# Value rows 32 places earlier in the gather order, with 14 row buffers split 9 and 5 in the second pass

## The diff under test

- The value rows of tile 0 follow the dot rows of tile 1 at a distance of 8 in place of 40 (`SKEW`), and `groups_by` lets TensorE take the groups correspondingly earlier. The coefficients of tile 0 are made earlier for it.
- Two more row buffers are freed from other data (20 to 22). While dot rows and value rows alternate, dot rows have 9 buffers in place of 6 (base and spare), and value rows 5 in place of 6.
- Room for them: coefficients are spread in chunks of 16 tokens in place of 32, so that `wide` is half as large; the gate's tanh is written to `z` itself; several buffers move.
- The output projection of the sample rows puts its eight matmuls on four groups of 32 output rows and adds the four parts with one more matmul each.
- The per-layer-embedding steps behind the passes stand at other groups.

```diff
-SKEW = 40
+SKEW = 8
+CHUNK = 16
+N_CHUNKS = P // CHUNK
...
+                if (n, h, q) == (1, 0, 0):
+                    steps += [("coef", 0, 0, 0)]
                 if later < 16:
                     steps += [("top", later // 8, later % 8, q)]
             if (n, h) == (0, 7):
                 steps += [("index_t", 0, 0, 0), ("gates", 0, 0, 0)]
-            if (n, h) == (1, 1):
-                steps += [("coef", 0, 0, 0)]
...
-    groups = max(0, (dots - SKEW + 6) // 4) + max(0, mark - MARK_GELU[1]) * RATE // 2
-    return min(groups, 32 if mark <= MARK_COEF[1] else 64)
+    groups = max(0, (dots - SKEW) // 4) + max(0, mark - MARK_GELU[1]) * RATE // 2
+    return min(groups, 32 + 2 * max(0, mark - MARK_COEF[1]))
 
 
 IN_PASS = groups_by(N_MARKS - 1)
-EARLY = max(0, 4 * (IN_PASS - 32) + 4)
+EARLY = max(0, 4 * (IN_PASS - 32) + 8)
 MARK_KEPT = next((mark for mark in range(N_MARKS) if groups_by(mark - 1) >= 32), N_MARKS)
-CHUNK_MARK = [next((mark for mark in range(N_MARKS) if groups_by(mark - 1) >= 8 * place - 8), N_MARKS) for place in range(8)]
-CHUNK_MARK[4:] = [max(mark, MARK_COEF[1]) for mark in CHUNK_MARK[4:]]
+CHUNK_MARK = [next((mark for mark in range(N_MARKS) if groups_by(mark - 1) >= (place - 1) * CHUNK // 4), N_MARKS)
+              for place in range(2 * N_CHUNKS)]
+CHUNK_MARK[N_CHUNKS:] = [max(mark, MARK_COEF[1]) for mark in CHUNK_MARK[N_CHUNKS:]]
+LEFT = 64 - IN_PASS
...
-BASE_U, BASE_V, SPARE, LATE_U, LATE_V = (0, 1, 2, 3, 8, 9), (4, 5, 6, 7), (10, 11), (12, 13, 14, 15), (16, 17, 18, 19)
-N_ROWS = 20
+BASE_U, BASE_V, SPARE, LATE_U, LATE_V = (0, 1, 2, 3, 8, 9), (4, 5, 6, 7, 21), (10, 11, 20), (12, 13, 14, 15), (16, 17, 18, 19)
+N_ROWS = 22
...
-            allowed = BASE_U + (SPARE if at < first_v else LATE_U if at >= first_late else ())
+            allowed = BASE_U + (SPARE if at <= last_u else LATE_U if at >= first_late else ())
             if lent <= at < first_v:
                 allowed += BASE_V
         else:
-            allowed = BASE_V + SPARE + (LATE_V if at >= first_late else BASE_U if at > last_u else ())
+            allowed = BASE_V + (SPARE if at > last_u else ()) + (LATE_V if at >= first_late else BASE_U if at > last_u else ())
...
-    ffn_row = m.at(W + 9504, 1024)
+    ffn_row = [m.at(W + 9504, 1024), m.at(0, 1024)]
...
-    row_buf = ring + [m.c(C_EXPAND, 1024), m.c(C_EXPAND + 1024, 1024), m.attT_flat[0][:, 0:1024], m.c(C_SEL, 1024)] + late
+    row_buf = ring + [m.c(C_EXPAND, 1024), m.c(C_EXPAND + 1024, 1024), m.attT_flat[0][:, 0:1024], m.c(C_SEL, 1024)] + late + \
+        [m.at(R + 11328, 1024), m.at(16832, 1024)]
     slots = [m.slot[0], m.slot[1], m.at(R + 4096, 4096)]
...
-    wide = [m.at(R + 10240 + 1056 * i, 1056) for i in range(2)]
+    wide = [m.at(R + 10240 + 544 * i, 544) for i in range(2)]
...
+                    if b == 21:
+                        pool.wait_ge(w["merge_rows"], 2)
+                elif b == 20:
+                    pool.wait_ge(a["s_score"], 1)
...
-                nc.scalar.activation(z_tanh, bank[unit % 2][:, :], ACT.Tanh, scale=0.5).then_inc(a["z_tanh"], 1)
+                if 4 * p + j:
...
-                place = 4 * n + i
+                place = N_CHUNKS * n + i
                 if place >= 2:
-                    last = V_PLACE[n, 32 * i - 33] if i >= 2 else V_PLACE[n - 1, 32 * i + 95]
+                    last = V_PLACE[n, CHUNK * (i - 1) - 1] if i >= 2 else V_PLACE[n - 1, P + CHUNK * (i - 1) - 1]
                     act.wait_ge(a["v_used"], last + 1)
                 else:
                     act.wait_ge(a["index_columns"], 1)
-                src = coef_t.rearrange("p (j q) -> p q j", j=4)[:, 8 * i:8 * i + 8]
-                dst = wide[place % 2][:, 31:1055:32].rearrange("p (q j) -> p q j", j=4)
+                src = coef_t.rearrange("p (j q) -> p q j", j=4)[:, 4 * i:4 * i + 4]
+                dst = wide[place % 2][:, 31:543:32].rearrange("p (q j) -> p q j", j=4)
...
-                nc.vector.scalar_tensor_tensor(z[:, t], z_tanh, 1.0, bank[unit % 2][:, :], ALU.add,
+                nc.vector.scalar_tensor_tensor(z[:, t], z[:, t], 1.0, bank[unit % 2][:, :], ALU.add,
...
+            def sample_out(j, u):
+
+                w, out = next_unit((0, "out", j), u)
+                for k in range(8):
+                    at = 32 * (k % 4)
+                    last = nc.tensor.matmul(out[at:at + 32, :], merged[:, k, 0:32], w[:, 512 * k:512 * k + 512],
+                                            start=(k < 4), stop=(k >= 4), skip_group_check=True)
+                last.then_inc(a["proj_ready"], 1)
...
                 for j in range(2):
-                    for t in range(T + (p == 0)):
-                        w, out = next_unit((p, "out", j), t)
-                        r, cols = (N_S, slice(0, N_S)) if t == T else (P, tile_cols(t))
+                    if p == 0 and j:
+                        sample_out(j, 0)
+                    for t in range(T):
+                        w, out = next_unit((p, "out", j), t + (p == 0 and j == 1))
                         for k in range(8):
-                            last = nc.tensor.matmul(out[0:r, :], merged[:, k, cols], w[:, 512 * k:512 * k + 512],
-                                                    start=(k == 0), stop=(k == 7))
+                            last = nc.tensor.matmul(out[:, :], merged[:, k, tile_cols(t)],
+                                                    w[:, 512 * k:512 * k + 512], start=(k == 0), stop=(k == 7))
                         last.then_inc(a["proj_ready"], 1)
                         if p:
                             beside(MERGE_MARK + 20 + 2 * j + t)
+                        elif j:
+                            pe.wait_ge(a["part_kept"], 5 + t)
+                            nc.tensor.matmul(bank[2 + t][0:N_S, :], m.sum8, zs_part, start=True, stop=True).then_inc(
+                                a["part_sum"], 1)
+                    if p == 0 and j == 0:
+                        sample_out(j, T)
...
-                if group % 8 == 0:
-                    pe.wait_ge(a["chunk_ready"], 4 * n + group // 8 + 1)
+                if group % 4 == 0:
+                    pe.wait_ge(a["chunk_ready"], N_CHUNKS * n + group // 4 + 1)
...
-                if group == IN_PASS - 32 + 5:
+                if group == 31 - 2 * LEFT // 3:
                     ple_turn(0)
-                if group == IN_PASS - 32 + 10:
+                if group == 31 - 3 * LEFT // 8:
                     ple_products(0)
-                if group == 28:
+                if group == 29:
```

More of the change, by code:

```diff
@@ L1205, in mixer_and_peer @@
     x = m.at(5184, 2048).rearrange("p (n d) -> p n d", n=T)
-    W = 7296
+    W = 7232
     xpad = [m.at(W + 1036 * i, 1036).rearrange("p (c t) -> p c t", c=4) for i in range(2)]
@@ L1210, in mixer_and_peer @@
     tanh = m.at(W + 4184, 1056).rearrange("p (c t) -> p c t", c=4)
[L1211 to L1219, removed]
+    rows = m.at(W + 5240, 768).rearrange("p (k c) -> p k c", k=T)
+    xdt = m.at(W + 6008, 512).rearrange("p (k e c) -> p k e c", k=T, e=4)
+    xdt_end = m.at(W + 6520, 512).rearrange("p (k e c) -> p k e c", k=T, e=4)
+    z = m.at(W + 7032, 1024).rearrange("p (k c) -> p k c", k=T)
+    decay = [m.at(W + 8056 + 512 * i, 512).rearrange("p (e t) -> p e t", e=4) for i in range(2)]
+    off = m.at(W + 9080, 256)
+    cb_kept = m.c(C_RES)
+    h_out = m.at(W + 9336, 256).rearrange("p (c n) -> p c n", c=2)
     gates = m.at(W, 16 * WX).rearrange("p (c t) -> p c t", t=WX)
@@ L1236, in mixer_and_peer @@
     x_row = [m.at(12288 + 1024 * i, 1024) for i in range(2)]
[L1237 to L1241, removed]
+    p_cols = [t.rearrange("p (k t) -> p k t", k=2) for t in (m.at(14336, 256), m.c(C_CAUSAL, 256))]
+    end_row = m.at(14592, 1024)
+    hx_s8 = m.at(15616, 1024)
+    s_row = m.at(15616, 1024, N_S)
+    coef_w = m.at(16640, 64).rearrange("p (k b) -> p k b", k=N_US)
     R = 17856
@@ L1322, in mixer_and_peer @@
                  "tap_ready", "pad_ready", "tails", "conv_ready",
-                 "tanh_ready", "xc_ready", "z_tanh", "z_ready", "zs_part", "zs_kept", "zs_sum", "zs_tanh", "zs_ready",
+                 "tanh_ready", "xc_ready", "z_tanh", "z_used", "zs_part", "part_kept", "part_sum", "zs_tanh", "zs_ready",
                  "turn_ready", "turn_free", "xdt_ready", "acs_ready",
@@ L1328, in mixer_and_peer @@
                  "squares", "inverse", "roots", "scaled", "ys_steps", "ys_sum", "ys_root",
-                 "y_turned", "y_columns", "gates", "merged", "x_in", "xs_in", "x_ready", "x_spilled", "row_in", "keys_in",
+                 "y_turned", "y_columns", "gates", "merged", "x_in", "x_ready", "x_spilled", "row_and_keys_in",
                  "ffn_square", "ffn_inverse", "ffn_root", "ffn_scaled", "ffn_turned", "ffn_columns", "score_ready",
@@ L1364, in _ @@
                             sp.wait_ge(a["h_stored"], 16 * G)
-                        sp.dma_start(ffn_row, ins["norm_rows"][0].partition_broadcast(P)).then_inc(a["row_in"], 16)
```

(87 more changed lines are left out.)

## The computation

```python
def peer(h, w_peer_q, peer_keys1, peer_keys2, peer_u, peer_v):
    ...
    gate = jax.nn.softmax(sc, axis=-1)
    ...
    def block_fn(args):
        xb, eb, gb = args
        u = peer_u[eb]
        act = jax.nn.gelu(jnp.einsum('thkd,td->thk', u, xb, preferred_element_type=jnp.float32))
        return jnp.einsum('thk,thkd->td', (gb * act).astype(xb.dtype), peer_v[eb])
```

## Where the time went without the edit

| | before |
|---|---|
| median of 3 runs | 2743.21 us |
| profiled execution, its own time | 2743.03 us |
| its span | 2741.2 us |
| granted TensorE clock, mean | 0.821 |
| TensorE busy | 1922.0 us (70%) |
| VectorE busy | 1472.6 us (54%) |
| GpSimd busy | 1175.6 us (43%) |
| HBM traffic | 286 GB/s over the span |

### One profiled run, no edit

The page is one execution under the profiler, slowest core; times in us unless marked ns, Lnnn a source line. Parts: engine busy times, 40 slices in busy tenths (PEclk is TensorE's granted clock), DMA queues, the critical chain, the costliest instruction groups (busy, mean ns, idle before and its releaser), DMA issues.

```text
span 2741.2 us, 24229 instructions
## 1 busy us (share of the span) xinstructions
PE 1922.0 (70%) x8502; PEld 1146.5 (42%) x8502; DVE 1472.6 (54%) x3330; ACT 481.0 (18%) x1274; POOL 1175.6 (43%) x1179
## 2 busy tenths in 40 slices
PE   7997999989989987488765765997124234434676
PEld 3444776668665556466533443554001001100212
DVE  3344367751148778579866443023698976653001
ACT  1123155531021223133311100011000100001011
POOL 2101011100015344334355565546476777677672
PEclk9897799989999995689977887998557566756998
DMA  6535246544349777757577998999999999999994
GB/s 239 195 139 195 100 171 213 193 157 156 138 173 359 255 275 254 284 186 249 208 288 287 362 348 325 407 402 361 372 406 410 409 409 409 369 409 407 394 399 169
DMA packets 189864, 786.89 MB, mean 287 GB/s; under 512 B 22160, under 2 KB 26576, under 8 KB 178480
## 3 DMA queue, kind: packets, MB, share of 16 engines
q0 software_dynamic: 161152, 588.44, 57.2%
q1 hardware_dynamic: 17424, 174.24, 16.6%
q10 hardware_dynamic: 11168, 22.66, 2.2%
HBM read 757.67 MB, written 27.59 MB: 286 GB/s over the span
## 4 chain that ended last, share of the span: by engine, by line
PE 37%; DVE 17%; DMA 14%; POOL 11%; issue 6%; ACT 3%; ACTq 0%; POOLq 0%; DVEq 0%
PE bank L2550 15%; POOL mem L1469 11%; DMA mem<-in_peer_v,mem 9%; DVE mem L2354 7%; PE bank L2801 5%; PE bank L780 4%; DMA mem<-in_peer_u,mem 4%; PE bank L2570 3%; PE bank L2721 2%; PE pair L2847 2%; DVE mem L2004 1%; PE pair L2627 1%; PE bank L831 1%; PE bank L798 1%; PE bank L2847 1%
## 5 line engine op out<-in xcount | busy, mean ns | idle before, releaser
L1469 POOL DMA_INDIRECT mem<-in_peer_u,mem x520 | 576.8, 1109 | 729.1 <-DVE mem L2354 377.9
L2801 PE MATMUL bank<-mem 128*32 128x512 f32 x2048 | 354.1, 830 | 604.5 <-DMA mem<-in_peer_v,mem 603.0
L1469 POOL DMA_INDIRECT mem<-in_peer_v,mem x520 | 513.3, 987 | 277.2 <-issue 140.6
L2550 PE MATMUL bank<-mem 128*128 128x264 f32 (+1 forms) x2688 | 619.5, 391 | 17.9 <-DVE mem L2022 16.0
L2550 PEld LDWEIGHTS bank<-mem 128*128 128x128 f32 x2688 | 519.3, 195 | 127.9 <-issue 28.0
L2801 PEld LDWEIGHTS bank<-mem 128*32 128x32 f32 x2048 | 75.4, 135 | 837.6 <-issue 833.2
L2354 DVE CUSTOM_DVE_ANT_0 mem<-mem,pair 128x1024 f32<-128x1024 f32 x256 | 302.4, 1217 | 169.3 <-DMA mem<-in_peer_u,mem 132.6
L2354 DVE CUSTOM_DVE_ANT_1 mem<-mem 128x1024 f32<-128x1024 f32 x256 | 301.2, 1221 | 84.1 <-DMA mem<-in_peer_u,mem 81.4
L780 PE MATMUL bank<-mem 128*128 128x512 f32 x576 | 269.9, 627 | 2.0 <-DVE mem L666 1.0
L780 PEld LDWEIGHTS bank<-mem 128*128 128x128 f32 x576 | 115.6, 205 | 146.0 <-issue 145.0
L2570 PE MATMUL bank<-mem 128*128 128x512 f32 x256 | 114.9, 602 | 0.0
(11 more groups left out here) (333 smaller groups left out, 2182.3 us busy)
## 6 DMA issues: line engine op xcount, KB each, us to landing
mem<-in_stream SPq DMA_DIRECT2D x74, 2048.0 KB, 8.7
mem<-in_peer_u,mem POOLq DMA_INDIRECT x520, 8.5
mem<-in_peer_v,mem POOLq DMA_INDIRECT x520, 10.0
mem<-in_cache POOLq DMA_DIRECT2D x32, 256.0 KB, 4.8
mem<-in_state_ssm POOLq DMA_DIRECT2D x16, 512.0 KB, 5.5
mem<-bc_spill POOLq DMA_DIRECT2D x8, 1024.0 KB, 5.4
out_ssm_sample<-mem POOLq DMA_DIRECT2D x16, 512.0 KB, 5.0
out_kv<-mem ACTq DMA_DIRECT2D x9, 512.0 KB, 10.3
```

The costliest lines, as they stand in the source:

```text
L1469: nc.gpsimd.indirect_dma_start(buf, None, ins[table], bass.IndirectOffsetOnAxis(idx, 0)).then_inc(arrived, 16)
L2550: last = nc.tensor.matmul(out[:, cols], w[:, width * k + P * t:width * k + P * t + P], src[:, k, cols], start=(k == 0), stop=(k == n_k - 1))
L2801: last = nc.tensor.matmul(acc[half][32 * j:32 * j + 32, :], wide[(group // 8) % 2][:, at:at + 32], row_buf[ROWS["v", i][0]][:, 512 * half: ...
```

## Measured

New time over old: 1.0213, so slower.

| | before | after |
|---|---|---|
| median | 2741.47 us (4 runs) | 2800.11 us (2796.34 to 2805.95, 4 runs) |
| ratio to before | | 1.0213, 95% interval 1.0193 to 1.0233 |
| span of the profiled execution | 2741.2 us | 2796.2 us |
| granted TensorE clock, mean | 0.821 | 0.815 |
| TensorE / VectorE / GpSimd busy | 1922.0 / 1472.6 / 1175.6 us | 1918.2 / 1472.8 / 1154.3 us |

The change made the kernel slower by 2.1%, some 59 us. No engine has more work; the same rows are moved and used, at another time.

A forecast was written before the change was run, and what follows sets the result against it. The prediction took row transfers to bound the kernel from about 1700 us on, with slack in the DMA engines earlier. It summed 2743 - 41 + 18 - 5 = 2715 us, range 2682 to 2752 us.

The forecast's parts named there:

- What bounds the end: From about 1700 us on, row transfers bound the kernel: DMA engines full at 409 GB/s, 1.28 us a gather.
- 32 value gathers earlier, 41 us: 32 more value gathers ahead of tile 1's last dot row shorten the full stretch by 41 us, if pass 1 keeps its length.
- Nine dot buffers give back half of what seven more groups cost, 18 us stay: In pass 1, seven more TensorE groups cost 35 us; nine dot buffers free VectorE's dots from the loop, leaving 18 us.
- The loop as the strongest way to the other side: Fewer value buffers lengthen each of 30 groups by 2 us; pass 1 grows 60 us, giving 2757 us; any slowdown over 0.5%: 0.17.
- The sample rows' shorter projection, 5 us in pass 0: In pass 0, the shorter output projection of the sample rows gains 5 us, by the prediction's own estimate.

## Review

### Why the prediction was wrong

The prediction was 2715 us, faster; measured were 2800.11 us, slower by 2.1%.

**The main cause.** In the stretch where GpSimd alternates dot rows and value rows, the change leaves value rows five buffers. TensorE takes value rows in groups of four. So one row of the next group can be fetched ahead, and the other three only once a group is done: three value gathers and the dot gathers between them are issued in a row, the last lands, and the next group starts, 16.9 us after the one before in a typical turn, where the kernel before took 12.9 us. GpSimd issues all gathers in one fixed order, so the dot rows stop with the value rows. From 1300 to 1800 us it stood 190.1 us for TensorE's groups (69.4 us before), and VectorE waited 192.7 us for dot rows (72.3 us before). Runs show it: with the split alone moved from 9 and 5 to 8 and 6, the kernel took 2744.55 us, and with 7 and 7 it took 2709.04 us, against 2800.11 us.

**A second cause, which the prediction did not have.** The change adds two row buffers that are taken from other data, and GpSimd waits in its one order when it first comes to them: 23.9 us at the ninth dot row and 36.3 us at the 117th. At a matmul ahead of the first value row pass 1 was 13.6 us later than in the kernel before, although the first dot gather came 7.5 us earlier. This is read from the traces: the four kernels with these buffers start the same matmul of the pass at 1204.5 to 1214.9 us, the two without at 1180.1 and 1190.9 us. No run takes the waits out alone, so what they cost in the end is not shown; the kernels with 8 and 6, and 7 and 7, have such waits too, so that their gain over the change isn't touched by it.

**What bounds the end: right.** The prediction held that the kernel is bound by row transfers from about 1700 us on, 1.28 us a row, and that rows moved earlier shorten that stretch. That rule holds for the loss too, roughly: up to 2100 us the changed kernel issued 44 gathers fewer than the kernel before (419 against 463 GpSimd instructions from 1200 us on), worth 56 us, and its span is 55.0 us longer. Counted up to 2300 us the deficit is 55 gathers, 70 us, and up to 2600 us 40, 51 us, so the close agreement is partly luck.

**32 value gathers earlier, 41 us: conditional, and the condition failed.** The gain was counted for a pass 1 of unchanged length. Pass 1's output projection started 72.4 us later. That the early rows are worth something where they have buffers is seen with 7 and 7: 23 gathers more than before by 2100 us, and 32 us faster, of which about 6 us belong to the rest of the change. With five value buffers the early rows make things worse: with the distance put back to 40 dot rows and nine and five buffers kept, the kernel took 2773.09 us.

**Nine dot buffers give back half of what seven more groups cost, 18 us stay: this step failed.** The prediction said that nine buffers take VectorE's dots out of the loop. They took out GpSimd's waits for dot buffers (97.9 us before, none among its waits after, from 1300 to 1800 us), and that helped nobody, since the next dot gather stands behind a value gather with no buffer. VectorE waited longer for dot rows, not less. The term was counted at 18 us; pass 1's output projection came 72.4 us later, 58.8 us of it in the stretch with value rows. It was also counted for the seven added groups only, where the longer turn falls on every group that runs beside the dots, a median of 17.5 us in place of 12.9 us. With the distance at 40 and no added group, going from 6 and 6 buffers to 9 and 5 lengthened the median turn from 12.7 to 15.8 us. It moved the output projection from 1749.6 to 1803.4 us, half of it (27.0 us) in the stretch with value rows and half (26.8 us) before, where the waits for the two added buffers stand. The time went from 2734.40 to 2773.09 us, 39 us for the split and these waits together. The rest, from 2773.09 to 2800.11 us, came with the early value rows on the same five buffers; these runs don't divide it between the seven added groups and two waits of GpSimd at the first value rows, 22.6 us for their indices and 28.4 us for the first group.

**The loop as the strongest way to the other side: the right mechanism, too small and too unlikely.** The prediction named, at a chance of 0.17 for any slower time, that fewer value buffers lengthen every turn and hold the dot rows back in GpSimd's order. It priced this at 2 us for each of 30 groups, 60 us of pass 1, and 2757 us. The stretch with value rows did grow by about that, 58.8 us, though the median turn grew by 4.6 us; with the early waits it was 72.4 us. The time missed in how the two sums were put together: 41 us were still taken off for early rows, though rows held up by the loop aren't early. With transfers as the bound the two are one sum, the count of gathers issued by a fixed time.

**The sample rows' shorter projection, 5 us in pass 0: fits, not shown alone.** The first dot gather, which comes after that projection, is issued at 799.9 us in place of 807.4 us. With old distance and old split the rest of the change together took 2734.40 us against 2740.61 us, ratio 0.9976 (0.9960 to 0.9992).

The Trainium skill, page "DMA: Bandwidth & Descriptors", section "Anatomy of one DMA — SWDGE (gpsimd) path", says that any wait on a semaphore is done by the issuing sequencer before dispatch, and that the DMA engines don't wait. This case's trace agrees: the waits for a free value buffer stand on GpSimd, 190.1 us of them from 1300 to 1800 us, and hold the dot gathers behind them.

### What to carry to other kernels

Count buffers of a stream against the group that its consumer takes at once: with groups of four, five buffers fetch one row ahead, six two and seven three, and here each of the two steps up from five was worth 36 to 56 us. Where one queue issues several streams in a fixed order, the stream that is short of buffers can set the pace of all, and buffers given to another stream did not help here; ask which wait ends last before the queue's next issue, not which stream looks long. Before moving work earlier into idle transfer time, check that the buffers let the transfers be issued then, and where a new buffer is taken from other data, ask when that data is free and what stands behind the first wait for it. Then price the change as a whole by the number of transfers issued at a fixed time.

### What the runs showed that was not expected

A buffer added to a stream delayed it at first: the ninth dot gather, which the kernel before issued at 819.84 us, stood until 835.93 us for the buffer that was added. A single buffer out of fourteen, moved from one stream to the other, was worth 2%: from 9 and 5 to 8 and 6 the time fell by 55.6 us, and from there to 7 and 7 by another 35.5 us. The landing times did not move with the split: from 1400 to 1700 us the median from issue to landing of a value row is 6.3 us before, 6.3 us after and 6.7 us with 7 and 7, though the traffic there is 329, 292 and 370 GB/s.
